# A hybrid decoder trunk on 8 cores: value products of two attention steps together, one channel norm moved into the merge, two roots and one weight request moved

## The diff under test

- The value products of attention steps s - 3 and s - 2 run together at every odd s, instead of one step at every s; ScalarE copies their two results out one after the other.
- For H = 0 the channel norm of block 1 leaves the query stage: squares after the queries, mean and variance just ahead of the merge, root, scaling and SiLU within the first two units. Its subtractions go from VectorE to GpSimd. The first four units run in the order (0,0), (1,0), (0,1), (1,1).
- The convolution of block 0 goes in pieces of 4 taps with two sums of squares between, instead of 2 and one; block 1's is cut otherwise, with its last pieces inside the next projection.
- For H = 3 the two roots of the previous half-layer's last norm go from between the key and value copies to behind the first two query copies, and what uses them moves back; their PSUM banks are held out of the ring until then.
- The first weight tile is asked for without waiting for the first piece of x.

The diff, all but a few of its surrounding lines:

```diff
@@ -470,6 +470,11 @@
+    def units(H):
+        order = [(j, b) for j in range(8) for b in range(2)]
+        return [(0, 0), (1, 0), (0, 1), (1, 1)] + order[4:] if H == 0 else order
     FIN = ((6, 7), (4, 5), (0, 1), (2, 3))
@@ -669,7 +674,8 @@
         def attend(H, s):
-            if 0 <= s - 2 < 16:
+            if s % 2 and s > 1:
+                weighted(H, s - 3)
                 weighted(H, s - 2)
@@ -766,7 +772,7 @@
         def norm_out(H, i, n):
-            p = bank(take(("ny", H, i), ("ny_ln", H, i)), (n,))
+            p = bank(take(("ny", H, i), ("ny_ln", H, i), H == 2), (n,))
             pe.wait_ge(*ev("yp_a" if H == 2 else "ny_a", H, i))
@@ -788,9 +794,10 @@
             glu(0, 3, 0)
-            for k in range(8):
-                conv(0, 2 * k, 2)
+            for k in range(0, 8, 2):
+                conv(0, 2 * k, 4)
                 norm1_part(1, k)
+                norm1_part(1, k + 1)
             conv(0, 16, 4)
@@ -800,18 +807,19 @@
             glu(0, 3, 1)
-            short(0, 0, 1, ((1, 0, 5), (1, 5, 5)))
-            conv(1, 10, 5)
+            short(0, 0, 1, ((1, 0, 4), (1, 4, 4)))
+            conv(1, 8, 4)
             keys(0, 0)
-            conv(1, 15, 4)
+            conv(1, 12, 4)
             values(0, 0)
-            conv(1, 19, 4)
             keys(0, 1)
+            conv(1, 16, 4)
             keys_turn(0, 0)
-            conv(1, 23, 4)
             values(0, 1)
-            conv(1, 27, 4)
             keys_turn(0, 1)
+            table1(0)
+            short(0, 1, 0, ((1, 20, 4), (1, 24, 4)))
+            conv(1, 28, 3)
@@ -827,22 +835,18 @@
                 keys_turn(H, 1)
-            else:
-                table1(0)
-                short(0, 1, 0)
             for i in range(12):
                     query(H, i)
-                if H == 0 and i == 1:
-                    channel_norm_mean(0, 1)
                 if 0 < i < 8:
                     query_turn(H, i - 1)
-                if H == 0 and i == 2:
-                    channel_norm_square(0, 1)
                 if H == 0 and i == 3:
                     short(0, 1, 1)
+                if H == 3 and i == 3:
+                    banks.release(("ny", 2, 0))
+                    banks.release(("ny", 2, 1))
                 if H and i in (3, 6):
@@ -862,11 +866,12 @@
             short(H, 3, 1)
-            for j in range(8):
-                for b in range(2):
-                    for ni in range(3):
-                        merge(H, j, b, ni)
-                    attend(H, 2 * j + b + 1)
+            if H == 0:
+                channel_norm(0, 1)
+            for u, (j, b) in enumerate(units(H)):
+                for ni in range(3):
+                    merge(H, j, b, ni)
+                attend(H, u + 1)
@@ -1086,7 +1091,7 @@
             ac.wait_ge(*ev("cl_1", H, b))
-            m = fresh(("cl", H, b), ("cl_c", H, b, 3))
+            m = fresh(("cl", H, b), ("cl_pc" if H == 0 and b else "cl_c", H, b, 3))
             ac.activation(out=m, in_=bank(banks.at(("cl_1", H, b))), func=AF.Identity, scale=1.0 / 512).then_inc(*done("cl_mean", H, b))
@@ -1202,12 +1207,10 @@
             values(0, 1)
+            short_copy(0, 1, 0)
+            short_tap(0, 1, 0)
             for c in range(4):
                 conv_out(c, 1)
-            short_copy(0, 1, 0)
-            for c in range(4):
-                channel_square(0, 1, c)
-            short_tap(0, 1, 0)
@@ -1216,28 +1219,20 @@
                 key(H, 0)
-                if H == 3:
-                    ny_root(2, 0)
                 values(H, 0)
                 key(H, 1)
-                if H == 3:
-                    ny_root(2, 1)
                 values(H, 1)
             for i in range(12):
-                if H == 0 and i == 4:
-                    query(0, 4)
-                    channel_out(0, 1)
-                    query(0, 5)
                 if 0 <= i + AHEAD[H] < 8:
                     gate_u(H, i + AHEAD[H])
-                if i < 8 and (H or i not in (4, 5)):
+                if i < 8:
                     query(H, i)
-                if H == 0 and i == 1:
-                    channel_mean(0, 1)
+                if H == 0 and i > 7:
+                    channel_square(0, 1, i - 8)
+                if H == 3 and i < 2:
+                    ny_root(2, i)
                 if H == 0 and i == 3:
-                    short_copy(0, 1, 1)
-                    channel_root(0, 1)
-                    short_tap(0, 1, 1)
+                    short(0, 1, 1)
                 if H and i in (3, 6):
@@ -1252,23 +1247,30 @@
             short(H, 3, 1)
-            for u in range(16):
-                j, b = divmod(u, 2)
+            if H == 0:
+                channel_mean(0, 1)
+            for u, (j, b) in enumerate(units(H)):
                 if u:
                 merge(H, j, b, 0)
+                if H == 0 and u == 0:
+                    channel_root(0, 1)
                 if u:
                 merge(H, j, b, 2)
-                if u:
+                if u % 2 == 0 and u:
+                    attended(H, u - 2)
                     attended(H, u - 1)
                 turned(H, u)
+                if H == 0 and u == 1:
+                    channel_out(0, 1)
             merge_last(H, 0, 1)
+            attended(H, 14)
             attended(H, 15)
@@ -1720,10 +1722,8 @@
                 ct = centred[c]
-                if b:
-                    ve.wait_ge(*ev("cl_y", 0, 0, c))
                 if c == 3:
-                    ve.wait_ge(*ev("cl_var", 0, b))
+                    ve.wait_ge(*ev("cl_var", 0, 0))
             tt(ct, yC[:, c, cols(b)], FA[fa.at(("cl", H, b))], ALU.subtract).then_inc(*done("cl_c", H, b, c))
@@ -1736,16 +1736,17 @@
             tt(sq, mean, mean, ALU.mult).then_inc(*done("cl_m", H, b))
-            for c in range(3):
+            for c in range(3 if H or b == 0 else 0):
                 channel_sub(H, b, c)
             stt(rs[b], bank(banks.at(("cl_2", H, b))), 1.0 / 512, sq, ALU.mult, ALU.subtract).then_inc(*done("cl_var", H, b))
-            channel_sub(H, b, 3)
+            if H or b == 0:
+                channel_sub(H, b, 3)
             ve.wait_ge(*ev("cl_rs", H, b))
-            ve.wait_ge(*ev("cl_c", H, b, 3))
+            ve.wait_ge(*ev("cl_pc" if H == 0 and b else "cl_c", H, b, 3))
             for c in range(4):
@@ -1821,18 +1822,14 @@
                 key_c(0, 1)
+                offsets(0)
+            key_put(H, 0)
+            if H:
+                key_c(H, 1)
+            if H == 0:
+                short(0, 1, 0)
                 for r in range(2):
                     fill_queries(0, r)
-                offsets(0)
-            key_put(H, 0)
-            if H == 3:
-                final_pair(0, FIN[0])
-            if H:
-                key_c(H, 1)
-            if H == 3:
-                final_pair(1, FIN[0])
-            if H == 0:
-                short(0, 1, 0)
             query_a(H, 0)
@@ -1840,17 +1837,12 @@
                 query_c(H, i - 1)
-                if H == 0 and i == 1:
-                    channel_mean(0, 1)
                 if H == 0 and i == 3:
-                    short_edge(0, 1, 1)
-                    short_mul(0, 1, 1)
-                    short_keep(0, 1, 1)
-                    channel_scale(0, 1)
-                    short_taps(0, 1, 1)
-                    short_out(0, 1, 1)
-                if H == 3 and i in (2, 3, 6, 7):
-                    final_pair(i % 2, FIN[1 + i // 6])
+                    short(0, 1, 1)
+                if H == 3 and i in (1, 2):
+                    final_pair(i - 1, FIN[0])
+                if H == 3 and i in (4, 5):
+                    final_pair(i - 4, FIN[1])
                 if H and i in (3, 6):
@@ -1860,6 +1852,8 @@
                 gate_stats(H, ti)
+                if H == 3 and ti in (3, 5):
+                    final_pair(ti // 4, FIN[2])
             mix(H, 0, 0)
@@ -1872,12 +1866,15 @@
             short(H, 3, 1)
-            for u in range(16):
-                j, b = divmod(u, 2)
+            if H == 0:
+                channel_mean(0, 1)
+            for u, (j, b) in enumerate(units(H)):
                 if u:
                 soft_scale(H, u)
+                if H == 0 and u == 1:
+                    channel_scale(0, 1)
                 if H == 3 and 0 < u < 3:
@@ -2094,7 +2091,6 @@
             src = weight_src(0, "cf0")
-            po.wait_ge(*ev("x0", 0))
             po.dma_start(out=W[0][:, 0:2048], in_=src[:, 0:2048]).then_inc(*landed("w0a"))
@@ -2174,6 +2170,14 @@
                 tt(SA[b], rs[b], s, ALU.add).then_inc(*done("cl_a", H, b))
+        def channel_sub(c):
+            if c == 0:
+                po.wait_ge(*ev("cl_mean", 0, 1))
+            if c == 3:
+                po.wait_ge(*ev("cl_var", 0, 1))
+            po.wait_ge(*ev("cl_y", 0, 0, c))
+            tt(centred[c], yC[:, c, cols(1)], FA[fa.at(("cl", 0, 1))], ALU.subtract).then_inc(*done("cl_pc", 0, 1, c))
@@ -2213,9 +2217,6 @@
             key_sum(H, 1)
```

(26 more changed lines are left out.)

## What the kernel has to compute

```python
def conformer_conv(z, w_dw, b_dw, ln_g, ln_b):          # mixer B
    a, gate = jnp.split(z, 2, axis=-1)
    y = a * jax.nn.sigmoid(gate)                        # GLU
    y = causal_depthwise_conv(y, w_dw) + b_dw           # width 31
    return jax.nn.silu(layernorm(y, ln_g, ln_b))        # the channel norm

# mixer C: 8 query heads, 2 key heads of 64, window 128, sinks
probs = (p / (jnp.sum(p, axis=-1, keepdims=True) + jnp.exp(sink - m))).astype(v.dtype)
out = jnp.einsum('bnhgqk,bnkhd->bnqhgd', probs, vb)     # the value products

def reference(x, ...):
    for l in range(DEPTH):
        proj = rmsnorm(x, norm_mix[l]) @ w_in[l]
        z_a, z_b, q, k, v, z_d, z_g = jnp.split(proj, PROJ_SPLITS, axis=-1)
        ys = jnp.stack([y_a, y_b, y_c, y_d], axis=0)
        branch = jnp.einsum('nbsc,ncd->nbsd', ys, w_branch[l])
        gates = jax.nn.sigmoid(z_g.reshape(b, s, N_BRANCH, D_MODEL))
        x = x + jnp.einsum('bsnd,nbsd->bsd', gates, branch) @ w_out[l]
        gate, up = jnp.split(rmsnorm(x, norm_ffn[l]) @ w_gate_up[l], 2, axis=-1)
        x = x + (jax.nn.silu(gate) * up) @ w_down[l]
    return rmsnorm(x, norm_final)
```

## Where the time went without the edit

| | |
|---|---|
| time, median of 3 runs | 2343.14 us (2342.93 to 2343.9) |
| profiled execution, its own time | 2341.67 us |
| span of its slowest core | 2340.4 us (cores: 2337.5 to 2340.4) |
| TensorE (PE) busy | 2299.5 us, 98% |
| VectorE (DVE) busy | 1526.8 us, 65% |
| ScalarE (ACT) busy | 857.7 us, 37% |
| GpSimd (POOL) busy | 512.2 us, 22% |
| chain that ended last | PE 95%, DVE 2%, issue 1%, DMA 1%, ACT 1% |

### Its profile

How to read it: one execution, slowest core, us unless ns; L and a number is a source line. 1 busy time by engine, 2 the same in 40 slices (tenths; PEclk the granted TensorE clock), 3 DMA queues, 4 the chain that set the end, 5 groups by cost and what they waited for, 6 DMA issues and landing times.

```text
span 2340.4 us, 38920 instructions; the slowest of 8 cores (2337.5 to 2340.4 us)
## 1 busy us (share of the span) xinstructions
PE 2299.5 (98%) x12698; PEld 1082.9 (46%) x12698; DVE 1526.8 (65%) x2541; ACT 857.7 (37%) x1785; POOL 512.2 (22%) x558
## 2 busy tenths in 40 slices
PE   6999999999999999999999999999999999999998
PEld 3444444444444444444444444444444444444445
DVE  3676547999557555999945654699975775453224
ACT  3454545222144554411133555431115445432112
POOL 1143332000124334100102433400013333320000
PEclk9999999999999999999999999999999999999999
DMA  7333377343554347543354435843335543564333
GB/s 166 63 60 69 57 173 146 72 79 61 126 104 82 55 84 194 113 84 69 80 127 81 76 68 120 179 90 72 67 69 99 110 84 66 104 136 81 67 63 97
DMA packets 54963, 221.99 MB, mean 95 GB/s; under 512 B 5360, under 2 KB 12144, under 8 KB 44272
## 3 DMA queue, kind: packets, MB, share of 16 engines
q0 software_dynamic: 27072, 163.85, 39.4%
q1 hardware_dynamic: 27408, 55.48, 7.5%
q10 hardware_dynamic: 288, 0.17, 0.0%
HBM read 366.55 MB, written 16.78 MB: 164 GB/s over the span
## 4 chain that ended last, share of the span: by engine, by line
PE 95%; DVE 2%; issue 1%; DMA 1%; ACT 1%; POOL 0%; DVEq 0%; ACTq 0%; SPq 0%; POOLq 0%
PE psum L487 71%; PE psum L735 13%; PE psum L619 2%; PE psum L529 2%; PE psum L651 1%; PE psum L668 1%; DVE arena L1397 1%; PE psum L642 1%; DMA arena<-win 1%; PE psum L549 1%; PE psum L518 1%; PE psum L593 0%; DVE arena L1400 0%; PE psum L611 0%; DMA arena<-x 0%
## 5 line engine op out<-in xcount | busy, mean ns | idle before, releaser
L487 PE MATMUL psum<-arena 128*128 128x512 bf16 (+1 forms) x8104 | 1791.2, 377 | 4.0 <-DVE arena L1400 2.4
L487 PEld LDWEIGHTS psum<-arena 128*128 128x128 bf16 x8104 | 790.6, 98 | 926.5 <-issue 14.4
L1397 DVE SCALAR_TENSOR_TENSOR arena<-arena 128x1024 f32<-128x1024 bf16 (+5 forms) x672 | 639.6, 982 | 73.0 <-ACT arena L977 32.4
L2125 POOL TENSOR_TENSOR arena<-arena 128x512 f32<-128x512 f32 (+3 forms) x324 | 393.9, 1220 | 711.6 <-DVE arena L1397 497.9
L1397 DVE SCALAR_TENSOR_TENSOR arena<-arena,psum 128x512 f32<-128x512 f32 (+1 forms) x288 | 196.8, 685 | 322.4 <-PE psum L487 219.9
L735 PE MATMUL psum<-arena 128*128 128x512 bf16 x1408 | 332.6, 379 | 0.0
L1400 DVE TENSOR_TENSOR arena<-psum,arena 128x512 bf16<-128x512 f32 (+1 forms) x288 | 197.8, 691 | 171.2 <-PE psum L487 117.1
L1149 ACT ACTIVATE arena<-psum 128x512 f32<-128x512 f32 x176 | 104.9, 597 | 460.5 <-PE psum L735 446.2
L735 PEld LDWEIGHTS psum<-arena 128*128 128x128 bf16 x1408 | 137.7, 98 | 166.2
L1400 DVE TENSOR_TENSOR arena<-arena 128x4 f32<-128x4 f32 (+8 forms) x311 | 156.1, 517 | 57.3 <-ACT arena L977 14.1
L1137 ACT ACTIVATE arena<-psum 128x512 f32<-128x512 f32 x192 | 114.5, 596 | 182.4 <-PE psum L487 180.3
(11 more groups left out here) (110 smaller groups left out, 1079.0 us busy)
## 6 DMA issues: line engine op xcount, KB each, us to landing
arena<-wgu POOLq DMA_DIRECT2D x44, 1024.0 KB, 8.7
arena<-win POOLq DMA_DIRECT2D x48, 768.0 KB, 8.8
arena<-win POOLq DMA_DIRECT2D x26, 1024.0 KB, 11.4
arena<-wdn POOLq DMA_DIRECT2D x32, 704.0 KB, 6.1
arena<-wbr POOLq DMA_DIRECT2D x16, 768.0 KB, 8.3
arena<-wout POOLq DMA_DIRECT2D x8, 1024.0 KB, 14.3
xmid<-arena SPq DMA_DIRECT2D x16, 512.0 KB, 7.9
arena<-x SPq DMA_DIRECT2D x24, 256.0 KB, 6.3
```

The costliest lines, as they stand in the source:

```text
L487: ins = pe.matmul(out, lhsT=w[:, k * width + lo:k * width + lo + 128], rhs=rhs(k), start=k == 0, stop=k == nk - 1)
L1397: return ve.scalar_tensor_tensor(out=out, in0=in0, scalar=scalar, in1=in1, op0=op0, op1=op1)
L2125: return po.tensor_tensor(out=out, in0=in0, in1=in1, op=op)
```

## On the chip

About level: a run takes 0.26% less time than it did.

The changed kernel takes 2337.58 us against 2343.52 us for the kernel before (medians of 10 runs each, taken side by side). The ratio, which leaves out the runs in which one half of the cores shows a lower granted clock, is 0.9974 (95% interval 0.9963 to 0.9984): 6.1 us saved.

A forecast was written before the change was run, and what follows sets the result against it. The prediction took TensorE's own stream as the bound (busy 98% of the span, 95% of the chain of waits). Savings of 5.5 + 1 + 2.7 + 2.5 less 2 and 1.5 gave 8.2 us, so 2335 us, range 2328 to 2341.

The forecast's parts named there:

- The pairs: Value products in the four half-layers' merges: sixteen groups become eight in each, 32 groups fewer, about 5.5 us saved.
- the part for half-layer 0: Query stage, convolution and merge of half-layer 0: 2.5 us and 1 us saved, 1.5 us given back, 2.0 us net.
- the roots: Late key rotation waiting for its ScalarE copy behind a root and its tables: moving the roots behind saves 2.7 us.
- the early request: Start of the kernel: weights asked for at once share the DMA engines with x, 2 us of delay counted.
- the upper price: Merge: each removed group of value products saves 0.23 us, if the switch also lengthens the dense products between.
- The lower price: Merge: each removed group of value products saves only its fixed price, 0.12 us.
- the query stage: First query stage: TensorE waits 4.0 us for VectorE and ScalarE; the norm leaves it, 2.5 us saved.
- fewer switches between the first convolution and the sums of squares: First block's convolution: halving its switches to and from the sums of squares saves perhaps 1 us.
- 1.5 us given back: Norm's tables inside the merge, later request for third gate weights and closer key rotations: 1.5 us lost together.
- the late gate weights that were feared: Third gate weights, requested later: a loss counted within 1.5 us for three items together, not sized apart.
- The strongest way to the other side: Start and first merge steps: x held back 3.3 us, branch products and transposes wait 8 us, 2345 us; slower: chance 0.05.

## Afterwards

### Why the prediction was right in sum, and wrong in two of its terms

The forecast was 2335 us, 8.2 us faster, with 2328 to 2341 as its range. Measured were 2337.58 us and 6.1 us. That the sum came so near is in part luck. The pairs were counted at 5.5 us and saved 7.5 alone; the part for half-layer 0 was counted at 2.0 us net and saved 4.9 alone. Against these 4.9 us that were not counted stand two terms that were taken too kindly: 2.7 us for the roots, which alone showed no gain in time, and a loss of 2 us for the early request, which cost 6.1 to 8.2.

**Main cause.** The gain comes from the paired value products: alone they took the kernel before from 2343.5 to 2336.0 us, 7.5 us. The rearrangement of half-layer 0 alone saved 4.9 us more. The early weight request gave back half of that or more: taken alone it cost 8.2 us, and with the request put back behind x the changed kernel went from 2337.4 to 2331.3 us. The roots alone showed no gain in time (2344.2 us, interval 2341.4 to 2347.0).

**Value products: right in kind, a little small.** The step priced a removed group at 0.12 to 0.23 us and counted 5.5 us for 32 of them. The trace after shows 17.54 us for two units of the merge where they took 17.78 us, 0.24 us a group, so the upper price was the true one: a group of value products (128x64) between full products (128x128) costs at both of its ends. The lower price counted one end, which is seen within the group: sixteen products together take 0.57 us, two groups of eight took twice 0.35. The other end is hidden in the dense products ahead: 36 of them take 7.86 us when value products follow and 7.77 us when transposes do. Each merge became 1.8 us shorter. That the change of tile is what costs, and not something else about these products, was not tried apart. The Trainium skill says (TensorEngine Tiling (Array Packing), Key Properties): "Changing tiling mode (not just tile) drains the TensorE". The trace agrees in that a group costs 0.24 us beyond its products; a drain as such it does not show.

**The early request: the term that failed.** The step counted 3.3 us of DMA time for the first 0.5 MB of weights and took 2 us as the delay of x. The request cost 8.2 us alone. For the first piece of x that price was somewhat small: the piece landed 4.9 us later (14.08 instead of 9.15 us), and the first projection began 3.1 us later (17.27 instead of 14.22, slowest cores). But the request does not stand alone. When the first tile lands, GpSimd asks for three more at once. In the kernel before these were asked for from 14.52 us on, behind the second piece of x (9.23 to 10.68 us); now they go out from 13.48 us on, beside it (14.15 to 16.95 us), and a request of that piece took 14.6 us to land instead of 6.1. The second half of the projection began at 34.24 us instead of 21.35, and the convolution started at 50.1 us instead of 38.3 (median of the cores). Holding only those three until the second piece had landed let its requests land in 4.0 to 5.0 us on four cores, and the convolution started between 40.7 and 43.2 us there. So some 7 to 8 of the 11.8 us belong to the requests that follow, and 4 to the first. There was also little to win: in the kernel before only two of the eight cores show a wait for that first tile, of 2.3 and 2.4 us. The Trainium skill states (DMA: Bandwidth & Descriptors, Queues, rings and completion order) that each DMA engine takes turns between the queues that have work for it. The traces agree in that x, on its own queue, landed later when weights were in flight on another (14.6 us against 5.0); how the two share was not measured.

**What gave part of it back.** The delay of the convolution did not all last. With the request put back behind x the convolution came 10.4 us earlier, but 5 of these were lost again before the merge. In the slowest core's trace with the request put back TensorE stood still for 6.6 us at two places inside unbroken runs of products; in the changed kernel it was 1.9 us at the same places. Such stops add up to 5.2 us with the request put back and to 1.5 us in the changed kernel (first 105 us, median of the cores). On six of the eight cores with the request put back the granted clock also fell to 0.50 for 3.4 us behind one of these stops, by estimate a loss of half of that, 1.7 us; in the changed kernel it did not fall there on any core. Together these are about the 5 us. A 16 KB packet of the instruction queue landed 1.2 to 1.5 us before each stop of over 1 us ended with the request put back. This points to waits for instructions, which are shorter when TensorE comes later; no run tried it.

**The roots: right about the wait, wrong about its worth.** The step read a wait of 2.7 us at a key rotation late in the kernel and counted all of it. The wait went, but the next thing TensorE needs is the query weights, and on the slowest core it waited 3.4 us for them where it had waited 1.2; with only the roots moved, 3.9 us, and no gain in the time. The median core did gain: with only the roots moved its waits there fell from 5.9 to 3.6 us, and it took 2338.5 us on average against 2340.2, some 1.6 us. The stretch from the values to the merge of half-layer 3 is 2.2 us shorter with the roots alone and 3.4 us in the changed kernel; what the other parts do to it was not separated.

**Half-layer 0: a little small.** The step counted 2.5 us for the query stage, 1 us for fewer switches between the first convolution and the sums of squares, and 1.5 us given back, 2.0 us net. The part alone saved 4.9 us (interval 1.9 to 7.7, so the 2.0 are just within it). The waits of 4.0 us in the query stage all went. The switches were worth 0.8 us: 64 convolution products with their two sums take 1.60 us where they took 1.81, four times. In the first units of the merge 1.8 us came back, where transposes wait for VectorE; the late gate weights that were feared cost 0.4 us.

**The strongest way to the other side** named x held back by 3.3 us and waits of 8 us in the first units of the merge. Half of it was real: the second piece of x came far later than that, but the merge gave back only 1.8 us, and the pairs carried the sum.

### What to carry to other kernels

A group of small products put between large ones can have a price at both of its ends, as the 0.24 us here; read the far end from the length of the large run beside an unbroken one, and multiply by the number of groups that go. Before an early request is called free, follow what its landing sets off: the requests chained to it move too, and may land in front of the data that the engine waits for first. A wait taken away is worth only what the next wait behind it leaves, so look at what lands last there, and on which cores: a gain on the median core need not reach the slowest.

### What was not expected of the hardware

In the first 105 us of every trace TensorE stops inside runs of products that wait for no semaphore; the profile puts these stops down to "issue". They add up to 4.8 to 8.1 us on the cores of the kernel before (longest stop 3.2 us), to 0.5 to 3.7 us in the changed one (1.6 us), and to 3.4 to 8.9 us with the request put back (3.6 us). The eight traces hold 109 of over 1 us, and each of them ended 1.2 to 1.6 us after the end of a 16 KB packet of the instruction queue. That TensorE waits for its instructions there is the likely reading; no run changed that queue.

With the slower start came another clock: on the changed kernel's slowest core the granted clock stays at 1.00 up to 100 us, while with the request put back it was 0.89 in the first 30 us and 0.95 in the next 30. On seven of the eight cores of the changed kernel it never falls in the first 150 us; in the kernel before it falls to 0.50 (1.2 GHz) on every core, for 6.8 to 13.6 us in all.
